# The opening of a fused two-block program: order of its first loads, row scalings between column sums, first input slice in two token halves

### Which function is being tuned?

```python
def rms_norm(x, g):
    xf = x.astype(jnp.float32)
    y = xf * lax.rsqrt(jnp.mean(xf * xf, axis=-1, keepdims=True) + EPS)
    return (y * g.astype(jnp.float32)).astype(x.dtype)

def modulate(x, shift, scale):
    return x * (1.0 + scale) + shift

def short_conv_mixer(h, w_in, conv_w, w_out):
    gate_b, gate_c, v = jnp.split(h @ w_in, 3, axis=-1)
    return (gate_b * dwconv_centred(gate_c * v, conv_w)) @ w_out

# first block (one layer)
    m_l = (jax.nn.silu(c) @ ada_w[0] + ada_b[0])[:, None, :]
    sh1, sc1, g1, sh2, sc2, g2 = jnp.split(m_l, 6, axis=-1)
    hl = modulate(rms_norm(lat, norm_g[0, 0]), sh1, sc1)
    lat = lat + g1 * short_conv_mixer(hl, sc_w_in[0], sc_conv[0], sc_w_out[0])
    hl2 = modulate(rms_norm(lat, norm_g[0, 1]), sh2, sc2)
    lat = lat + g2 * expert_choice_ffn(hl2, moe_router[0], moe_w_gate[0], moe_w_up[0], moe_w_down[0])
# second block: the same frame, with an mLSTM and pooling mixer and a routed MoE of 32 experts
```

### What was edited?

The loads of the two conditioning rows go first on ScalarE's queue, then the eight input tiles, then SiLU straight from a PSUM transpose of those 16 rows, and only then the other rows. Eight small loads (routers, biases, gate weights) are issued by GpSimd. SyncE issues the first input slice after the 16 modulation chunks. The row statistics and scalings are done in two halves; the first half of the scalings and the second half of the variances stand after the twelfth of the 16 sums. The first input slice is computed in two halves of tokens, with transposes of the second half between the products of the first; for each odd group ScalarE writes the modulated value to the scratch tile too, in VectorE's place. The transposes use PSUM banks 1, 3, 5 and 6. The diff, without the lists of semaphore names and counts (`var_ready` and `rstd_ready` now count 2):

```diff
@@ -458,9 +458,9 @@
 
         for a in range(4):
             ada_chunk(ada1, 0, a, a % KD, a // KD, first=True)
-        in_chunks(0, 0)
         for a in range(4, 16):
             ada_chunk(ada1, 0, a, a % KD, a // KD)
+        in_chunks(0, 0)
 
         for f in range(KD):
             if f < KD - 1:
@@ -606,8 +606,19 @@
         pool.affine_select(out=causal[:], in_=causal[:], compare_op=ALU.is_ge, fill=-1e30, base=0,
                            pattern=[[1, P]], channel_multiplier=-1).then_inc(S["masks"], 1)
 
-        pool.wait_ge(S["var_ready"], 1)
-        pool.tensor_tensor(stat[:, 2, :], stat[:, 1, :], neghalf[:], ALU.pow).then_inc(S["rstd_ready"], 1)
+        pool.dma_start(router1[:], io["moe_router"].rearrange("(k p) n -> p k n", p=P)).then_inc(S["small_in"], 16)
+        b_groups, b_experts = (io[n].rearrange("a b -> (a b)").partition_broadcast(P)
+                               for n in ("b_router_group_2", "b_router_expert_2"))
+        for dst, src in ((w_if[:], w_in2[:, :, 3 * F2:3 * F2 + 8]),
+                         (router2[:, :, 0:4], io["w_router_group_2"].rearrange("(k p) n -> p k n", p=P)),
+                         (router2[:, :, 4:NR2], io["w_router_expert_2"].rearrange("(k p) n -> p k n", p=P)),
+                         (bias2[:, 0:4], b_groups), (bias2[:, 4:NR2], b_experts),
+                         (gbias[0:4, 0:1], io["b_igate_2"]), (gbias[32:36, 1:2], io["b_fgate_2"])):
+            pool.dma_start(dst, src).then_inc(S["small_in"], 16)
+        for half in range(2):
+            pool.wait_ge(S["var_ready"], half + 1)
+            pool.tensor_tensor(stat[:, 2, 4 * half:4 * half + 4], stat[:, 1, 4 * half:4 * half + 4],
+                               neghalf[:, 0:4], ALU.pow).then_inc(S["rstd_ready"], 1)
 
         for part in range(6):
             pool.wait_ge(S["ada_done"], summed(B, part))
@@ -847,20 +858,13 @@
         act.wait_ge(S["rows_zero"], 1)
         for b in range(2):
             for name, (first, n) in row_at[b].items():
-                act.dma_start(rows[first:first + n, b, :], io[name]).then_inc(S["rows_in"], 16)
-        for t in range(NT):
-            act.dma_start(xz[:, t, :], x_tiles[:, t, :]).then_inc(x_in[t], 16)
-        act.dma_start(router1[:], io["moe_router"].rearrange("(k p) n -> p k n", p=P)).then_inc(S["small_in"], 16)
-        b_groups, b_experts = (io[n].rearrange("a b -> (a b)").partition_broadcast(P)
-                               for n in ("b_router_group_2", "b_router_expert_2"))
-        for dst, src in ((w_if[:], w_in2[:, :, 3 * F2:3 * F2 + 8]),
-                         (router2[:, :, 0:4], io["w_router_group_2"].rearrange("(k p) n -> p k n", p=P)),
-                         (router2[:, :, 4:NR2], io["w_router_expert_2"].rearrange("(k p) n -> p k n", p=P)),
-                         (bias2[:, 0:4], b_groups), (bias2[:, 4:NR2], b_experts),
-                         (gbias[0:4, 0:1], io["b_igate_2"]), (gbias[32:36, 1:2], io["b_fgate_2"])):
-            act.dma_start(dst, src).then_inc(S["small_in"], 16)
-        act.wait_ge(S["cols_ready"], 1 + past["cols_ready"])
-        act.activation(silu_c[:], cols[:, 0, 0:16], ACT.Silu).then_inc(S["silu_ready"], 1)
+                act.dma_start(rows[first:first + n, b, :], io[name]).then_inc(
+                    S["c_here" if name in ("c", "c_2") else "rows_in"], 16)
+                if name == "c_2":
+                    for t in range(NT):
+                        act.dma_start(xz[:, t, :], x_tiles[:, t, :]).then_inc(x_in[t], 16)
+                    act.wait_ge(S["cols_tr"], 1)
+                    act.activation(silu_c[:], ps[:, 6, 0:16], ACT.Silu).then_inc(S["silu_ready"], 1)
 
         for t in range(NT):
             act.wait_ge(x_in[t], 16)
@@ -869,13 +873,6 @@
             act.activation(gate_c[:], xz[:, t, :], ACT.Square,
                            accum_out=stat[:, 0, t:t + 1]).then_inc(S["sq_done"], 1)
 
-        act.wait_ge(S["mod_ready"], 3)
-        for g in range(16):
-            half, c = g // KD, g % KD
-            act.wait_ge(S["tr_ready"], g + 1)
-            act.activation(hH[:, c, half * 512:half * 512 + 512], ps[:, g % 4, :], ACT.Identity,
-                           bias=mod[:, 0, c:c + 1], scale=gain[:, 0, c:c + 1]).then_inc(S["tr_hi"], 1)
-
         def split_hi(q, m, dst, freed=None):
 
             split_landed(act, q, m)
@@ -886,10 +883,28 @@
         def in_splits(q, r):
             for p in range(3):
                 m = 3 * r + p
-                first = static(q) and q == 0 and m < 3
-                split_hi(q, m, wH[:, p, :], None if first else (S["f_part"], 6 * q + m - 2))
-
-        in_splits(0, 0)
+                split_hi(q, m, wH[:, p, :], (S["f_part"], 6 * q + m - 2))
+
+        def token_hi(g):
+            half, c = g // KD, g % KD
+            bank = (1, 3, 5, 6)[g % 4]
+            act.wait_ge(S["tr_ready"], g + 1)
+            if g % 2:
+                if g >= 3:
+                    act.wait_ge(S["tr_lo"], g - 1)
+                act.activation(vtmp[:, 1, :], ps[:, bank, :], ACT.Identity, bias=mod[:, 0, c:c + 1],
+                               scale=gain[:, 0, c:c + 1]).then_inc(S["mid_tr"], 1)
+            act.activation(hH[:, c, half * 512:half * 512 + 512], ps[:, bank, :], ACT.Identity,
+                           bias=mod[:, 0, c:c + 1], scale=gain[:, 0, c:c + 1]).then_inc(S["tr_hi"], 1)
+
+        split_hi(0, 0, wH[:, 0, :])
+        act.wait_ge(S["mod_ready"], 3)
+        for g in range(KD):
+            token_hi(g)
+        for p in (1, 2):
+            split_hi(0, p, wH[:, p, :])
+        for g in range(KD, 2 * KD):
+            token_hi(g)
 
         def f_step(q, r):
             f = 2 * q + r
@@ -1212,8 +1227,6 @@
     def _(dve):
         steps = Steps(dve, S["dve_steps"])
         dve.memset(rows[:], 0.0).then_inc(S["rows_zero"], 1)
-        dve.wait_ge(S["cols_tr"], 2)
-        dve.tensor_copy(cols[:], ps[:, 7, 0:2 * P].rearrange("p (a b) -> p a b", a=2)).then_inc(S["cols_ready"], 1)
         steps.mark(dve.memset(cv[:], 0.0))
 
         def ada_sum(q, a, k, first, silu_col, acc=acc):
@@ -1231,16 +1244,31 @@
         dve.wait_ge(S["silu_ready"], 1)
         for a in range(KD):
             ada_sum(0, a, a, a == 0, 0)
-
-        dve.wait_ge(S["sq_done"], NT)
-        dve.tensor_scalar(stat[:, 1, :], stat[:, 0, :], 1.0 / D, EPS, ALU.mult, ALU.add).then_inc(S["var_ready"], 1)
+        dve.wait_ge(S["cols_tr"], 3)
+        dve.tensor_copy(cols[:], ps[:, 7, 0:2 * P].rearrange("p (a b) -> p a b", a=2)).then_inc(S["cols_ready"], 1)
+
+        def variances1(half):
+
+            own = slice(4 * half, 4 * half + 4)
+            dve.wait_ge(S["sq_done"], 4 * half + 4)
+            dve.tensor_scalar(stat[:, 1, own], stat[:, 0, own], 1.0 / D, EPS, ALU.mult, ALU.add).then_inc(S["var_ready"], 1)
+
+        def normed_rows1(half):
+
+            dve.wait_ge(S["rstd_ready"], half + 1)
+            for t in range(4 * half, 4 * half + 4):
+                dve.tensor_scalar(xz[:, t, :], xz[:, t, :], stat[:, 2, t:t + 1], None, ALU.mult).then_inc(S["xn_done"], 1)
+
+        variances1(0)
         for a in range(KD, 2 * KD):
             if a == KD:
                 dve.wait_ge(S["mod_mm"], 1)
             ada_sum(0, a, a - KD, a == KD, 0)
-        dve.wait_ge(S["rstd_ready"], 1)
-        for t in range(NT):
-            dve.tensor_scalar(xz[:, t, :], xz[:, t, :], stat[:, 2, t:t + 1], None, ALU.mult).then_inc(S["xn_done"], 1)
+            if a == KD + 3:
+                normed_rows1(0)
+                variances1(1)
+        normed_rows1(1)
+        dve.wait_ge(S["cols_ready"], 1 + past["cols_ready"])
         dve.wait_ge(S["mod_mm"], 2)
         dve.tensor_tensor(mod[:, 0, 0:16], ps[:, 7, 256:272], col("ada_b", 0, 16), ALU.add).then_inc(S["mod_ready"], 1)
         dve.wait_ge(S["mod_ready"], 1)
@@ -1249,25 +1277,34 @@
         dve.tensor_tensor(gain[:, 0, :], gain[:, 0, :], col("norm_g", 0, 8), ALU.mult).then_inc(S["mod_ready"], 1)
         dve.wait_ge(S["mod_ready"], 3)
 
-        for g in range(16):
-            half, c = g // KD, g % KD
-            dve.wait_ge(S["tr_hi"], g + 1)
-            if g >= 2:
-                dve.wait_ge(S["tr_lo"], g - 1)
-            steps.mark(dve.tensor_scalar(vtmp[:, g % 2, :], ps[:, g % 4, :], gain[:, 0, c:c + 1], mod[:, 0, c:c + 1],
-                                         ALU.mult, ALU.add))
-            steps.wait()
-            at_g = (slice(None), c, slice(half * 512, half * 512 + 512))
-            dve.tensor_tensor(hL[at_g], vtmp[:, g % 2, :], hH[at_g].bitcast(F32), ALU.subtract).then_inc(S["tr_lo"], 1)
-
         def split_lo(q, m, high, dst):
 
             dve.wait_ge(S["split_hi"], 6 * q + m + 1)
             dve.tensor_tensor(dst, ring[:, m % SPLIT_RING, :], high.bitcast(F32),
                               ALU.subtract).then_inc(S["split_done"], 1)
 
-        for p in range(3):
+        def token_lo(g):
+
+            half, c = g // KD, g % KD
+            dve.wait_ge(S["tr_hi"], g + 1)
+            if g % 2:
```

(72 more changed lines are left out.)

### What did one profiled run look like?

How to read it: one execution, slowest core, us unless ns; L and a number is a source line. 1 busy time by engine, 2 the same in 40 slices (tenths; PEclk the granted TensorE clock), 3 DMA queues, 4 the chain that set the end, 5 groups by cost and what they waited for, 6 DMA issues and landing times.

```text
span 2432.2 us, 30819 instructions
## 1 busy us (share of the span) xinstructions
PE 2040.1 (84%) x9461; PEld 1673.5 (69%) x9461; DVE 1743.0 (72%) x1905; ACT 1248.2 (51%) x1450; POOL 290.6 (12%) x300
## 2 busy tenths in 40 slices
PE   1899989945999999999398888963999999999960
PEld 1688867844877877787276676852888877777750
DVE  4566745478999999998515454543999899899856
ACT  1211102204777777776304332212888888888742
POOL 0000001100100000000201450113000001101114
PEclk9899989957999999999598999985999999999985
DMA  8077653524999999997611102352999999999965
GB/s 276 24 234 257 231 194 130 204 82 183 375 386 381 382 384 383 378 380 279 238 35 44 44 18 104 114 207 96 381 399 398 400 398 398 399 399 398 400 251 197
DMA packets 282287, 636.08 MB, mean 262 GB/s; under 512 B 24596, under 2 KB 61736, under 8 KB 282220
## 3 DMA queue, kind: packets, MB, share of 16 engines
q1 hardware_dynamic: 246112, 523.30, 58.6%
q0 software_dynamic: 27120, 96.33, 11.2%
q10 hardware_dynamic: 8988, 15.58, 1.8%
HBM read 575.80 MB, written 59.33 MB: 261 GB/s over the span
## 4 chain that ended last, share of the span: by engine, by line
PE 60%; DVE 13%; DMA 9%; issue 5%; SPq 4%; ACT 3%; POOL 2%; DVEq 0%; ACTq 0%; POOLq 0%
PE ps L1870 18%; PE ps L1871 18%; PE ps L1873 18%; SPq L554 4%; DMA ring<-in_w_expert_up 3%; DMA ring<-in_w_expert_gate 2%; DVE mL L1754 1%; DMA h_dram<-h2t 1%; PE ps L1960 1%; DVE top_i L1390 1%; DVE mL L1407 1%; DVE top_v L1389 1%; DVE affT L1392 1%; ACT mH L958 1%; PE ps L1999 1%
## 5 line engine op out<-in xcount | busy, mean ns | idle before, releaser
L1754 DVE TENSOR_TENSOR mL<-ring,mH 128x1024 fp32r<-128x1024 f32 x384 | 459.9, 1221 | 49.2 <-ACT mH L1127 40.2
L1407 DVE TENSOR_TENSOR mL<-ring,mH 128x1024 fp32r<-128x1024 f32 x384 | 459.0, 1223 | 32.9 <-ACT mH L958 13.8
L958 ACT ACTIVATE mH<-ring 128x1024 fp32r<-128x1024 f32 x384 | 403.2, 1061 | 95.5 <-PE ps L1873 95.4
L1870 PE MATMUL ps<-mH,xsH 128*128 128x512 f32 x1088 | 437.8, 402 | 7.3 <-DVE mL L1754 4.3
L1127 ACT ACTIVATE mH<-ring 128x1024 fp32r<-128x1024 f32 x384 | 401.1, 1058 | 78.4 <-DMA ring<-in_w_expert_gate 29.5
L1873 PE MATMUL ps<-mH,xsL 128*128 128x512 f32 x1088 | 426.9, 392 | 0.0
L1871 PE MATMUL ps<-mL,xsH 128*128 128x512 f32 x1088 | 426.1, 392 | 0.0
L1870 PEld LDWEIGHTS ps<-mH,xsH 128*128 128x128 f32 x1088 | 205.6, 189 | 48.4 <-issue 7.3
L1873 PEld LDWEIGHTS ps<-mH,xsL 128*128 128x128 f32 x1088 | 205.4, 189 | 45.7
L1871 PEld LDWEIGHTS ps<-mL,xsH 128*128 128x128 f32 x1088 | 206.0, 189 | 39.9
L1870 PE MATMUL ps<-mH,hidH 128*128 128x512 f32 x544 | 215.0, 395 | 6.9 <-DVE mL L1754 3.5
(11 more groups left out here) (374 smaller groups left out, 3022.4 us busy)
## 6 DMA issues: line engine op xcount, KB each, us to landing
ring<-in_w_expert_gate SPq DMA_DIRECT2D x144, 512.0 KB, 13.3
ring<-in_w_expert_up SPq DMA_DIRECT2D x144, 512.0 KB, 12.6
ring<-in_w_expert_down SPq DMA_DIRECT2D x144, 512.0 KB, 12.7
ring<-in_moe_w_gate SPq DMA_DIRECT2D x128, 512.0 KB, 8.3
ring<-in_moe_w_up SPq DMA_DIRECT2D x128, 512.0 KB, 7.9
ring<-in_moe_w_down SPq DMA_DIRECT2D x128, 512.0 KB, 8.4
ring<-in_ada_w SPq DMA_DIRECT2D x96, 512.0 KB, 5.6
yslot_dram<-xz POOLq DMA_DIRECT2D x32, 512.0 KB, 6.8
```

What stands on the lines that cost most here:

```text
L958: act.activation(mH[:, m % WSETS, :], ring[:, m % RING, :], ACT.Copy).then_inc(S["m1_hi"], 1)
L1407: dve.tensor_tensor(mL[:, m % WSETS, :], ring[:, m % RING, :], mH[:, m % WSETS, :].bitcast(F32), ALU.subtract).then_inc(S["m1_lo"], 1)
L1754: dve.tensor_tensor(mL[:, wset, :], ring[:, slot, :], mH[:, wset, :].bitcast(F32), ALU.subtract).then_inc(S["m2_lo"], 1)
L1870: pe.matmul(o, high, rh, start=start, stop=False)
```

### How long did it take before?

| what | before |
|---|---|
| device time, median of 3 (lowest, highest) | 2435.32 us (2433.23, 2436.09) |
| the profiled execution's own time, and its span | 2434.14 us, 2432.2 us |
| TensorE matmul busy, share of the span | 2040.1 us, 84% |
| VectorE busy | 1743.0 us, 72% |
| ScalarE busy | 1248.2 us, 51% |
| TensorE waits for the sums on VectorE, 0 to 88 us, two waits | 39.5 us |
| VectorE waits for SiLU of the conditioning | 13.6 us |
| VectorE waits for TensorE to read the first eight sums | 3.6 us |
| last of the 16 sums on VectorE, from 55.42 us | 1.28 us |
| the eight row scalings on VectorE, from 56.62 us | 5.39 us |
| stretch 0 to 10 us: DMA share, rate | 0.83, 271 GB/s |
| stretch 88 to 122 us: TensorE busy | 34.00 us |

### What was predicted before the run?

One preparation chain (SiLU, sums, gain, token groups) bounds the program up to 87.9 us. Gain 17 us earlier and first matmul at 57 us, less a longer first slice, end it 23 us earlier: 2412 us, range 2404 to 2420.

### Did it help?

Run time stayed within half a per cent, down by 0.44%.

The changed kernel takes 2423.90 us (median of 6, 2422.29 to 2425.18) against 2434.75 us (median of 6, 2433.23 to 2436.09) before: a ratio of 0.9956, 95% interval 0.9943 to 0.9969. It is 10.85 us faster, where 23 us were forecast, and above the predicted range. The profiled execution's span is 2420.6 us.

The account below looks back on a forecast made before the run.

Parts of the forecast that it names:

- the sums end near 40 us instead of 56.7: Opening, VectorE's 16 sums: 8 MB plus 4 MB of tiles at 371 GB/s take 34 us, giving this end.
- the scalings moved ahead: Opening, VectorE: four row scalings moved between the sums take 2.7 us off the tail before the gain.
- SiLU comes 20 us earlier: Opening, ScalarE: conditioning rows first, only 3.74 us of input-tile issues ahead, so SiLU near 9 us.
- half the token groups follow shift and gain in about 12 us: Before the first matmul: half the groups, ScalarE sharing products, replace 25.6 us; first matmul at 57 us.
- The stretched first slice: TensorE's first slice: 32.4 us matmuls, 2 low clock, about 5 transposes, 2 to 3 waiting; ends near 99 us.
- The strongest way to slower: GpSimd's eight scattered loads block its queue, delaying reciprocal roots, and interleaving stretches the slice: about 2443 us; slower 0.02.
- the gain stays: After the first slice: same order and same work, so the 23 us gained there remain.

Follow-up runs that it names:

- the token part alone: Kernel before, opening and loads unchanged, with two token halves interleaved in the first slice and one product in four on ScalarE: 2428.95 us, ratio 0.9971.

### Why was the prediction wrong?

**The main cause of the shortfall: a wait for late rows stood in front of the ninth sum.** The forecast was 2412 us (2404 to 2420), a gain of 23 us; the kernel took 2423.9 us, a gain of 10.85 us. The step that failed is "the sums end near 40 us instead of 56.7" (the 16 sums on VectorE that make shift and scale): in the changed kernel they end at 51.7 us. The prediction counted the rows needed for SiLU and forgot the others (biases, norms, convolution taps). The change puts their loads behind the eight 512 KB input tiles on ScalarE's queue, where they land at 33.9 us, and it makes VectorE copy their transpose right behind the eighth sum, which ends at 25.85 us; TensorE waits for that copy before it reads the eight sums. VectorE stood 8.78 us, and since it freed no chunk, the transfers nearly stopped as well (19 GB/s from 31.5 to 39 us). Issued on GpSimd's queue instead, the same rows landed at 15.5 us and the kernel took 2415.3 us. With every load as in the changed kernel, the rows again landing at 34.0 us, and only the transposes and the copy placed later, it took 2415.3 us too. The wait at that place is thus shown as the cause. It is worth 8.6 us by the medians (8.1 us with each kernel taken against the kernel before in its own set of runs) and 10.4 us at the start of the second slice.

**The transfers did not set the end of the sums.** The prediction set it from volume: 12 MB (8 MB of chunks, 4 MB of tiles) at 371 GB/s, so 40 us. An estimate by volume is a lower bound: it holds only while somebody frees the places in the ring. With the wait moved, the sums end at 42.4 us, shift and gain stand at 45.8 us (45 forecast) and the first matmul comes at 56.5 us (57 forecast). So near a hit is in part luck. The transfers held up only the first eight sums, which end at 25.7 us there. From then on VectorE stood 3.58 us for TensorE to read those sums, worked through eight more sums and four row scalings, and waited for no chunk. The stretch from the last sum to shift and gain was mis-sized as well. The forecast took 2.7 us off it for the scalings moved ahead; it went from 5.6 to 4.2 us in the changed kernel, 1.5 us, as TensorE's second reading of the sums (3.57 us) then ended last and VectorE waited 1.08 us for it.

**That SiLU comes 20 us earlier was right.** It ran at 7.80 us instead of 28.58 us; 9 us was forecast. Of those 20.8 us, 6.45 us were left when shift and gain stood at 55.88 us. Part of the loss was foreseen: 16 sums now run against the tiles' transfers, and the waits for chunks grew from 3.8 to 7.9 us.

**That half the token groups follow shift and gain in about 12 us was right.** It took 10.7 us (55.88 to 66.55) against 25.6 us before for all groups.

**The stretched first slice was under-sized.** The forecast let it take 42 us: 32.4 us of matmuls, 2 us of low clock, 5 us of transposes, 2 to 3 us of waiting for the last groups. A further 1 us at the second slice was named; with it the terms add up to 43 us and to 100 us, not 99, for the slice's end. It took 44.3 us. The transposes were 3.5 us by the spacing of the products, less than forecast, and the wait was 2.61 us. The rest, some 5.8 us over the 32.4 us, is mostly the low clock, which came twice (granted 0.50 from 66.5 to 72.5 us and 0.66 from 92 to 97 us) where one short stretch was expected. In each of these two windows TensorE had 14 matmuls, which take 3.2 us at the full clock's 136 in 30.60 us, and was busy 5.95 and 4.86 us: an estimated 4.5 us lost to the clock, where 2 us were forecast. With the products all behind the transposes (2424.5 us) there was one such stretch, and the slice took 35.6 us. So the interleaving brought the first matmul forward by 11.4 us and gave 8.6 us back in the slice: 2.8 us net in the traces, 0.6 us in the times and not told from none.

**The strongest way to slower did not happen.** It was 2443 us, with GpSimd's queue blocked by its eight scattered loads and the reciprocal roots late. The eight loads were issued between 2.96 and 9.4 us, the longest in 1.13 us, and VectorE never waited for the roots.

**How the 11.7 us at the second slice divide:** 6.45 us are the opening's, and 5.2 us the token part's, measured by itself (with that part alone on the kernel before, 2428.95 us against 2434.23). What follows runs at the same shift, though not exactly: from GpSimd's load of the gate rows (behind the last slice) to the end the profiled executions took 2057.1 us before, 2057.5 us after, 2060.3 us with the wait moved, 2054.0 us with the rows on GpSimd's queue and 2060.5 us with the token part alone. So "the gain stays" held to about 3 us only: with the wait moved the second slice starts 22.1 us earlier than before, and the kernel is 18.9 us faster. What makes this scatter stays open. This is why small steps are better read at the second slice than at the end.

### What carries over to other kernels?

When the first link of a chain is brought forward by 20 us, every other input of that chain has to be dated again: list what each engine waits for in its own order, and when that lands now. Move a wait for late data to the last place before the data are used, and watch VectorE's program order, as a wait there also stops the ring it frees. A product cut in two to start earlier gives back its extra transposes, its pauses and TensorE's low clock after them; count these against the earlier start, since only the end of the slice is worth anything.

### What did the runs show of the hardware?

- Small loads behind large ones on one queue wait for them. The 13 row loads, 98 KB in all, issued by 16.3 us behind 4 MB of tiles on ScalarE's queue, landed at 33.9 us; issued on GpSimd's queue from 2.95 to 9.9 us they landed at 15.5 us, while the last tile came at 29.2 us. The Trainium skill, page "DMA: Bandwidth & Descriptors", section "Queues, rings and completion order", says that each DMA engine takes turns between the queues that have work and works off each queue's ring in order; these two landing times agree with it.
- The issue itself can stall: the same gate-weight load held ScalarE's queue for 9.34 us behind the tiles and took 0.91 us on GpSimd's, both when issued at 4.10 us and when issued at 10.81 us, with the tiles under way.
- A pause of 2.61 us behind eight transposes was followed by a fall from 2.4 to 1.2 GHz, although matmuls had run at the full clock from 72.5 us on. The granted clock was 0.66 over the 5 us from 92 us. It came in all four kernels with the interleaved slice, and not at that place in the one without, which has no pause there. Whether the pause or the transposes brought it no run here tells apart.
